# Hybrid encoder step: first gate weights split between embedding tiles, first expert's rows split first, tile counts by one scan, odd states stored from two queues

**Trace summary.** One profiled execution on the slowest core, in us unless ns is written; L12 is line 12 of the kernel. 1 busy time (PEld: TensorE's weight loads), 2 busy tenths in 40 slices (PEclk: granted clock), 3 DMA queues, 4 the chain that ended last, 5 costly groups with the idle time before them and its releaser, 6 DMA issues. The chain is left out here.

```text
span 2023.6 us, 26452 instructions
## 1 busy us (share of the span) xinstructions
PE 1904.7 (94%) x9524; PEld 1542.7 (76%) x9524; DVE 1119.5 (55%) x1385; ACT 836.0 (41%) x1018; POOL 208.2 (10%) x234
## 2 busy tenths in 40 slices
PE   6999999997999999997999898799999999999598
PEld 5888888875767777665887787578888888888486
DVE  5244433332334444325444433588888989888684
ACT  4123000010333434324222212477778787877442
POOL 1000211110000000000222000200000000110220
PEclk9999999998999999998999898799999999999799
DMA  9656011199787664683333434589999999998762
GB/s 344 226 182 237 34 67 67 44 361 297 263 287 256 234 222 170 225 296 133 140 129 115 149 123 195 238 322 395 394 401 398 400 391 398 396 398 343 278 203 78
DMA packets 122126, 497.29 MB, mean 246 GB/s; under 512 B 17728, under 2 KB 33608, under 8 KB 99272
## 3 DMA queue, kind: packets, MB, share of 16 engines
q1 hardware_dynamic: 112272, 470.27, 62.4%
q0 software_dynamic: 7200, 18.88, 2.7%
q10 hardware_dynamic: 2584, 7.21, 1.0%
HBM read 411.51 MB, written 92.14 MB: 249 GB/s over the span
## 5 line engine op out<-in xcount | busy, mean ns | idle before, releaser
L2593 DVE TENSOR_TENSOR expert_w_rounded<-arena,expert_w_rounded 128x2048 fp32r<-128x2048 f32 x126 | 282.8, 2287 | 35.9 <-ACT expert_w_rounded L2528 34.2
L162 PE MATMUL psum<-expert_w_rounded,expert_x_rounded 128*128 128x512 f32 x640 | 249.4, 390 | 0.0
L2528 ACT ACTIVATE expert_w_rounded<-arena 128x2048 fp32r<-128x2048 f32 x126 | 233.9, 1911 | 0.5 <-ACT arena L2236 0.5
L161 PE MATMUL psum<-expert_w_rounded,expert_x_rounded 128*128 128x512 f32 x504 | 202.1, 401 | 0.0
L161 PE MATMUL psum<-host_w_rounded,host_x_rounded 128*128 128x512 f32 x432 | 184.8, 428 | 16.4 <-DMA host_x_rounded<-hx_scratch 9.1
L163 PE MATMUL psum<-expert_w_rounded,expert_x_rounded 128*128 128x512 f32 x504 | 197.0, 391 | 0.0
L162 PE MATMUL psum<-host_w_rounded,host_x_rounded 128*128 128x512 f32 x432 | 172.6, 400 | 0.0
L163 PE MATMUL psum<-host_w_rounded,host_x_rounded 128*128 128x512 f32 x432 | 172.5, 399 | 0.0
L162 PEld LDWEIGHTS psum<-expert_w_rounded,expert_x_rounded 128*128 128x128 f32 x640 | 120.4, 188 | 23.2
L2528 ACT ACTIVATE first_gate_rounded<-arena 128x2048 fp32r<-128x2048 f32 x64 | 119.1, 1916 | 7.2 <-DMA arena<-w_gate_e 5.7
L161 PEld LDWEIGHTS psum<-host_w_rounded,host_x_rounded 128*128 128x128 f32 x432 | 83.5, 193 | 44.6 <-issue 18.7
(11 more groups left out here) (315 smaller groups left out, 3902.1 us busy)
## 6 DMA issues: line engine op xcount, KB each, us to landing
arena<-w_gate_e SPq DMA_DIRECT2D x32, 2048.0 KB, 15.9
arena<-w_up_e SPq DMA_DIRECT2D x32, 2048.0 KB, 16.3
arena<-w_down_e SPq DMA_DIRECT2D x32, 2048.0 KB, 14.7
host_x_rounded<-hx_scratch SPq DMA_DIRECT2D x54, 1024.0 KB, 5.4
y_scratch<-arena SPq DMA_DIRECT2D x49, 512.0 KB, 12.8
z_scratch<-arena SPq DMA_DIRECT2D x54, 256.0 KB, 5.3
arena<-w_in SPq DMA_DIRECT2D x6, 2048.0 KB, 10.5
arena<-x_all SPq DMA_DIRECT2D x18, 512.0 KB, 5.3
```

The lines of the kernel that those rows point to most:

```text
L161: nc.tensor.matmul(out, x_hi, w_hi, start=first, stop=False)
L162: nc.tensor.matmul(out, x_hi, w_lo, start=False, stop=False)
L2528: nc.scalar.activation(c.exact(his[0 if last_down(n, e) else n][:, half, :]), halves[b][n][:, half, :], ACT.Copy).then_inc(*w_hi_ready[n].inc)
L2593: nc.vector.tensor_tensor(c.exact(raw), raw, c.high(his[0 if last_down(n, e) else n][:, half, :]), ALU.subtract).then_inc(*w_lo_ready[n].inc)
```

**Timings so far.**

| what | value |
|---|---|
| time, median of 3 | 2021.46 us (2021.39 to 2029.72) |
| profiled execution | 2025.38 us, span 2023.6 us |
| TensorE busy | 1904.7 us, 94% |
| VectorE busy | 1119.5 us, 55% |
| ScalarE busy | 836.0 us, 41% |
| GpSimd busy | 208.2 us, 10% |
| granted TensorE clock, mean | 0.97 |

**Computes.**

```python
# retention_block, sample streams: the new state is an output
new_state = state * exp(log_g * T) + einsum('bjhd,bjhe->bhde', k * k_decay, v)

# hier_moe: top-1 group, then top-2 experts; rows sorted by expert
flat_e = (grp[:, None] * EXPERTS_PER_GROUP + top_i).reshape(-1)
order = jnp.argsort(flat_e)
xs = h[order // TOP_K]
sizes = jnp.bincount(flat_e, length=N_EXPERTS)
y = ragged_dot(silu(ragged_dot(xs, w_gate, sizes)) * ragged_dot(xs, w_up, sizes), w_down, sizes)
# channel_and_ple: embedding product, independent of the experts
x = x + hier_moe(...) + (p @ w_ple_proj) * sigmoid(rmsnorm(x, g_ple) @ w_ple_gate)
```

**Change tried.** The odd states are stored two by SyncE and two by ScalarE's queue. The counts of rows per expert over the tiles, eight dependent additions and one for the total, become one scan along the tiles of each expert that restarts at each expert (a factor of 0 at its first tile); the constant matrix `before` is lowered by 1, so that the scan's inclusive sums give the same ranks. The two high halves of the first gate weights are made after embedding tiles 1 and 3 in place of after tile 5, and their low halves on VectorE wait for the last embedding tile's low part. At the start of `stage_f` ScalarE and VectorE take the first expert's rows ahead of its up weights.

```diff
--- before.py
+++ after.py
@@ -184,7 +184,7 @@
     own = (i[:, None] // DEC_S % 2 == np.arange(2)[None, :])
     c["kdec_s"] = own[:, :, None] * ks[:, None, :]
     c["halfneg"] = np.full((P, 16), -0.5)
-    c["before"] = (i[:, None] < i[None, :])
+    c["before"] = (i[:, None] < i[None, :]) - 1.0
     c["ones"] = np.ones((P, P))
     c["gidx"] = np.broadcast_to(np.arange(NG), (P, NG))
     c["eidx"] = np.broadcast_to(np.arange(NE), (P, NE))
@@ -982,6 +982,12 @@
     proj_done, kv_stored = b["proj_done"], b["kv_stored"]
     rounds = [(par, hp) for par in range(2) for hp in range(2)]
 
+    def states(eng, par, some):
+        for j in some:
+            n = 2 * j + par
+            eng.wait_ge(*st_out(0, 16 * par + 8 + 2 * j + 2))
+            eng.dma_start(c.o["state_s"][n].rearrange("h d e -> d h e"), st[n]).then_inc(stored if par else even_stored, 16)
+
     @block.sync
     def _(sp):
         s.credit(sp)
@@ -1011,17 +1017,11 @@
         sp.dma_start(c.vA, c.o["v_all"].rearrange("t p n -> p t n")).then_inc(c.kv_in, 16)
         sp.dma_start(c.qz_tiles[:, 0].rearrange("p h n -> p (h n)"), row(c.qz, 0)).then_inc(*c.qz_in.inc(0))
 
-        def states(eng, par):
-            for j in range(4):
-                n = 2 * j + par
-                eng.wait_ge(*st_out(0, 16 * par + 8 + 2 * j + 2))
-                eng.dma_start(c.o["state_s"][n].rearrange("h d e -> d h e"), st[n]).then_inc(stored if par else even_stored, 16)
-
         for u in range(LEAD // KD):
             if u == LEAD // KD - 1:
                 sp.wait_ge(even_stored, 16 * DEC_B // 2)
                 H.load(sp, 1)
-                states(sp, 1)
+                states(sp, 1, (0, 1))
             H.load_rows(sp, u + 2)
             if u < LEAD // KD - 1:
                 H.store(sp, u)
@@ -1034,7 +1034,7 @@
             if u == 3:
                 sp.wait_ge(*rb_ready(last))
                 sp.dma_start(row(c.rb, NT - 1), rb.rearrange("p h n -> p (h n)")).then_inc(stored, 16)
-                states(sp, 0)
+                states(sp, 0, range(4))
         sp.wait_ge(*b["rb_stored"](6, 0))
         sp.wait_ge(*b["rb_stored"](7, 1))
         sp.wait_ge(c.consts_in, 32)
@@ -1049,6 +1049,8 @@
         nc.scalar.activation(c.exact(H.hi[0][:, 0:4]), raw[:, 0:4], ACT.Copy).then_inc(H.hi_ready, 1)
         for u in range(LEAD // KD):
             H.evict(act, u)
+            if u == LEAD // KD - 2:
+                states(act, 1, (2, 3))
 
     @block.gpsimd
     def _(pool):
@@ -2183,9 +2185,9 @@
     v, t32 = room.take(NT, NE), room.take(NT, NE)
     pick = [room.take(NT, NE) for _ in range(TOP)]
     top, first = [room.take(NT) for _ in range(TOP)], room.take(NT)
-    both, rank, base = room.take(NT, NE), room.take(NT, NE), room.take(NT, NE)
+    both, rank, upto, again = room.take(NT, NE), room.take(NT, NE), room.take(NE, NT), room.take(NE, NT)
     pg, gap = room.take(NT), room.take(NT)
-    count, extra, total, diff = room.take(NE), room.take(NE), room.take(NE), room.take(NE)
+    extra, total, diff = room.take(NE), room.take(NE), room.take(NE)
     over = Room(c, R2, KV)
     at_slot, at_block = over.take(TOP * NT, P), over.take(TOP * NT, IDS)
     grid, place = over.take(NE, 8), over.take(TOP, NT)
@@ -2247,10 +2249,10 @@
                 act.wait_ge(*gap_ready(0))
                 nc.scalar.activation(gap, gap, ACT.Exp).then_inc(*gap_exp.inc)
             evict(t)
-            if t == 5:
+            if t in (1, 3):
+                half = t // 2
                 act.wait_ge(c.expert_in[0][0], 16)
-                for half in range(2):
-                    nc.scalar.activation(c.exact(gate_hi[:, half]), gate_raw[:, half], ACT.Copy).then_inc(*gate_hi_ready.inc)
+                nc.scalar.activation(c.exact(gate_hi[:, half]), gate_raw[:, half], ACT.Copy).then_inc(*gate_hi_ready.inc)
 
     @block.gpsimd
     def _(pool):
@@ -2298,7 +2300,7 @@
         pe.wait_ge(*chosen(0))
         rows = both.rearrange("p t e -> p (t e)")
         nc.tensor.matmul(ps[:, 0, 0:NT * NE], T["before"], rows, start=True, stop=True)
-        nc.tensor.matmul(ps[:, 1, 0:NT * NE], T["ones"], rows, start=True, stop=True).then_inc(*counted.inc)
+        nc.tensor.matmul(ps[:, 1, 0:NE * NT], T["ones"], both.rearrange("p t e -> p e t"), start=True, stop=True).then_inc(*counted.inc)
         for t in range(1, 5):
             embedded(t)
         rows_transposed(6)
@@ -2338,13 +2340,12 @@
         V.tensor_tensor(both, pick[0], pick[1], ALU.add).then_inc(*chosen.inc)
         V.tensor_tensor(gap, top[1], top[0], ALU.subtract).then_inc(*gap_ready.inc)
 
+        link(V.memset(again, 1.0))
+        link(V.memset(again[:, :, 0], 0.0))
         dve.wait_ge(*counted(0))
-        seen = ps[:, 1, 0:NT * NE].rearrange("p (t e) -> p t e", t=NT)
-        link(V.memset(base[:, 0, :], 0.0))
-        for t in range(1, NT):
-            link(V.tensor_tensor(base[:, t, :], base[:, t - 1, :], seen[:, t - 1, :], ALU.add))
-        link(V.tensor_tensor(count, base[:, NT - 1, :], seen[:, NT - 1, :], ALU.add))
-        link(V.tensor_tensor(rank, base, ps[:, 0, 0:NT * NE].rearrange("p (t e) -> p t e", t=NT), ALU.add))
+        link(V.tensor_tensor_scan(upto.rearrange("p e t -> p (e t)"), again.rearrange("p e t -> p (e t)"), ps[:, 1, 0:NE * NT], 0.0, ALU.mult, ALU.add))
+        count = upto[:, :, NT - 1]
+        link(V.tensor_tensor(rank, upto.rearrange("p e t -> p t e"), ps[:, 0, 0:NT * NE].rearrange("p (t e) -> p t e", t=NT), ALU.add))
 
         link(V.tensor_tensor(grid, wide(count.unsqueeze(2), NE, 8), wide(T["blocks"][:, 0:8].unsqueeze(1), NE, 8), ALU.is_gt))
         link(V.tensor_reduce(extra, grid, AX.X, ALU.add))
@@ -2388,6 +2389,7 @@
         dve.wait_ge(*ids_done(0))
         link(V.tensor_scalar(empty, ps[:, 2, 0:NBLK], 0.0, NOWHERE, ALU.is_equal, ALU.mult))
         V.scalar_tensor_tensor(c.block_ids, ps[:, 2, 0:NBLK], -1.0, empty, ALU.add, ALU.add).then_inc(ids_ready, 1)
+        dve.wait_ge(*p_lo_ready(NT - 1))
         for half in range(2):
             dve.wait_ge(*gate_hi_ready(0, half + 1))
             V.tensor_tensor(c.exact(gate_raw[:, half]), gate_raw[:, half], c.high(gate_hi[:, half]), ALU.subtract).then_inc(*gate_lo_ready.inc)
@@ -2579,9 +2581,9 @@
                 ple_hi(3)
 
         act.wait_ge(c.ids_ready, 1)
+        rows_hi(0)
         w_hi(1, 0, 0, 0)
         w_hi(1, 0, 0, 1)
-        rows_hi(0)
         turns(act, turn)
 
     @block.vector
@@ -2631,8 +2633,8 @@
                 w_lo(1, e + 1, 1 - b, 0)
                 w_lo(1, e + 1, 1 - b, 1)
 
+        rows_lo(0)
         w_lo(1, 0, 0, 0)
-        rows_lo(0)
         w_lo(1, 0, 0, 1)
         turns(dve, turn)
 
```

**After the run.** About level: a run takes 0.46% less time than it did.

The changed kernel takes 2014.43 us (median of 6 runs, 2010.77 to 2020.0) against 2023.39 us for the kernel before (median of 6, 2019.94 to 2029.72). The ratio is 0.9954, with a 95% interval from 0.9938 to 0.997: 9.3 us less by the ratio (9.0 by the medians), where 16 us less were forecast, and 2014.43 us lies outside the forecast range of 2000 to 2012. The ratio lies within half a per cent of no change, to which the forecast gave a chance of 0.09.

The account below looks back on a forecast made before the run. The prediction took TensorE to bound the kernel, idle at two places. It summed 12.0 us from routing to the first expert, 16 us with the states' 4 us, and forecast 2005.5 us, range 2000 to 2012.

Parts of the forecast that it names:

- the room there: Routing: the gate split after tiles 1 and 3 was to delay those embedding tiles by about as much as the room there.
- the 12.0 that were summed up: Routing to first expert: 1.6 scan, 3.7 gate split, 1.9 GpSimd subtraction, 1.9 clock, 2.9 first rows, in us.
- the split and GpSimd's subtractions: Embedding tile 7: 3.7 us from the split no longer ahead of its high part, about 1.9 us off GpSimd's first subtraction.
- both places: Late first gate weights stalling ScalarE after tile 1, and the states' 4 us lost to the transfers that follow.
- strongest way to no gain: Gate weights land late, ScalarE holds back embedding tiles, the states' 4 us are lost: about 2019 us; no separate chance given.
- Two queues for the odd states: End of the sample states: ScalarE issues two of four, SyncE is through some 4 us sooner; 4 us counted.
- The scan: Routing: one scan for eight additions (1.76 us) and their neighbours saves about 1.6 us on VectorE's chain.
- 1.5 us of clock where 1.9 were forecast: Last two embedding tiles: with the gap gone they should stay at the high clock, about 1.9 us.
- Rows ahead of the up weights: First expert: its rows, taken before 3.71 us of up weights, start about 2.9 us sooner than at 1308.50.

**Why the gain is 9 us and not 16.**

**The main cause: the gate split was moved in front of work that the selection waits for.** The change lets ScalarE make the two high halves of the first expert's gate weights after embedding tiles 1 and 3, and the forecast took the delay of those tiles to be about as long as the room there. That is the step that failed. The room before was 2.75 us, TensorE's wait for VectorE ahead of the selection matmuls, less what the scan takes off VectorE's chain. The first half (1.92 us) stands in ScalarE's program ahead of tile 3's high part, and GpSimd's low part behind it takes 1.50 us beside VectorE's routing; so TensorE starts tile 3 at 19.06 us after the first routing instruction where it started at 16.33 before, and 2.73 us of the room are gone. The second half stands ahead of tile 5's high part. The transposes of tile 6 wait for that and stand just ahead of the selection in TensorE's program, which costs another 1.07 us of idle TensorE. And part of tiles 3 and 4 ran at the lower of TensorE's two clock levels, 1.2 GHz in place of 2.4. The mean granted clock in each stretch, from tile 3 to the selection (columns: stretch in us, its length, busy time and instructions of each engine, TensorE clock, DMA share, GB/s), first before, then changed:

```profile
1269.90:1278.90 9.00, 6.23 (x29) 4.88 (x29) 8.66 (x12) 4.83 (x12) 2.49 (x3) 1.00 1.03 436
```

```profile
1268.00:1276.60 8.60, 7.52 (x27) 5.78 (x28) 8.26 (x13) 4.21 (x8) 0.76 (x2) 0.82 1.01 429
```

In the changed kernel's trace the low clock follows TensorE's idle stretches ahead of tile 3 (1.07 and 1.20 us). It need not: in the kernel with the up weights put back ahead of the rows, whose instructions up to there are the same, idle stretches of 1.09 and 1.18 us were followed by matmuls at the high level, and the selection started 1.4 us sooner, at 26.32 us. In three traces with the halves after tiles 1 and 3 the selection starts at 26.32 to 27.89 us, although VectorE had its first operands by about 23.9; before it started at 25.31.

With both halves after tile 4 and nothing else altered, the selection starts at 24.04 us, the first gate product at 44.35 us in place of 49.34, and the kernel takes 2009.31 us. With both halves back after tile 5 the first gate product starts at 49.05 us. So the move as it was made gains nothing beyond the 1.4 us by which three executions of the same instructions differ at the rows' transposes, and the same split in ScalarE's idle time gains 5.0 us at the first expert, 3.6 us if the changed kernel's execution with the earliest rows is taken (transposes at 45.16 us against 41.60).

Up to the first gate product the changed kernel gains 7.5 us of the 12.0 that were summed up. Of the 4.5 us that are missing, 4.0 stand ahead of the selection, which was to start 1.6 us sooner and starts 2.4 us later. From the selection to tile 7 it gains 5.5 us, where the split and GpSimd's subtractions were put at 5.6. With both halves after tile 4 the whole is 12.5 us. That this lies so near the sum is in part luck: 1.5 us of it are the selection matmuls themselves, 2.46 us in place of 3.92, which the forecast did not count.

The forecast had named both places as its strongest way to no gain, the first for another reason: that the gate weights land late and ScalarE stalls on them. The trace shows no wait for the weights: ScalarE was idle for 0.40 us before the first half, as it was before the split in the kernel before. The time of the split itself was enough.

**Two queues for the odd states: 4 us forecast, 0.8 us in the trace of the changed kernel.** The step that failed is reading SyncE's 8.04 us of issue as work that halves with the stores. Two stores took 6.19 us and the load behind them 3.40 us (8.06 to 9.59 us together in the four traces with two queues); with the other two states not stored at all, the same two stores took 3.44 us and the load 2.47. From the first odd store to TensorE's next block it was 12.13 us before, 9.77 to 11.30 us with two queues, 7.63 us with 1 MB less. TensorE's wait was 7.28 to 7.95 us with two queues, 0.4 to 1.1 us less than the 8.37 of the one trace before. The transfers ahead are the limit: SyncE issues a load of 2 MB just ahead of the odd stores, and from 485 to 489 us the 16 DMA engines show a busy share of 1.01 in the kernel before and in the changed one. The Trainium skill says so of queues in general (DMA: Bandwidth & Descriptors, section Issuing engines are not separate DMA queues): DMAs started by several engines end up on the same 16 DMA engines, and starting them from more than one saves only the time to initiate them. The trace agrees: ScalarE's two took 1.02 us to hand over, and SyncE stayed held up.

**The scan: 1.6 us forecast, 0.57 us measured**, 12.59 to 12.02 us for the ranks. The eight additions (1.76 us) and their neighbours went, but the matmul group that counts rose from 0.65 to 1.14 us with its moving operand read across tiles, the scan took 0.76 us and the addition behind it 0.70 in place of 0.46. A scan of 32 elements took 0.22 us and one of 288 took 0.76, so 2.1 ns per further element; a two-input addition took 0.19 and 0.46 us, 1.05 ns. The Trainium skill (DVE: opcode table, instruction layouts, handler registers and perf-mode slots, section Datapath and trigger behaviour) states that the built-in scan runs at half throughput; the trace agrees, 2.1 against 1.05 ns. And 0.57 us on VectorE's chain was worth nothing where the selection waited for tile 6's transposes.

**What held.** The split no longer stands ahead of tile 7's high part, and GpSimd's last two subtractions take 0.74 us each where the two took 3.31 us beside VectorE's gate subtractions. The Trainium skill (SBUF — State Buffer, section SBUF: two separate sides) has VectorE operations with two SBUF inputs hold a port that GpSimd's reads need, for the whole instruction; the trace agrees, 0.74 us alone, 1.50 beside VectorE's routing in the changed kernel, and 2.62 for the first of the two beside its gate subtractions before. From tile 7's start to the rows' transposes it takes 7.48 us in place of 9.01, 1.5 us of clock where 1.9 were forecast. Rows ahead of the up weights are worth 2.93 us where 2.9 were forecast: 5.68 us from transposes to product with the old order put back, 2.75 us with the new. And the shift does reach the end, equal within 0.1 us over 29 experts; of these 11.8 us the last stage loses 0.7, as the two spans differ by 11.1.

**The account.** In the pair of traces the routing gives 7.2 us and the states 0.8: 8.0 us of the 9.3 measured (interval 6.1 to 12.5). The two spans differ by 11.1 us. Of that 0.9 us stood at 459 us, ahead of both places, and 3.1 us appear between 496 and 1249 us, where the change touches nothing: TensorE's busy time on the same 3960 matmuls there is 713.6 us in place of 716.5, at a mean granted clock of 0.98 in place of 0.97, so most of it is the clock. Four traces with the same instructions up to the routing start it anywhere from 1245.83 to 1249.35 us, so a part of this is the spread between executions; whether the states' change has a hand in the rest stays open.

**What to carry to other kernels.**

Before work is moved into a gap of an engine, look at what stands behind it in that engine's program and who waits for that: a split of 1.9 us ahead of a small operand delayed TensorE by 2.7 us, and with the whole split behind the last operand that the selection needs, the selection came no later than VectorE let it. Where the issue of a transfer takes many times its usual 0.3 to 0.4 us, count the transfers ahead of it before giving its share to another queue. A shorter chain pays only as far as the next event in program order that is late anyway: 0.57 us on VectorE's chain gave nothing here.

**What the runs showed that was not expected.**

The low clock moves about between executions of the same instructions. The rows' transposes came at 46.59, 45.16 and 45.23 us after the first routing instruction in three traces whose instructions up to there are the same, and the third expert at 85.19 and 83.39 us in the two of them that also share what follows. In the changed kernel's own trace the stretch after the second expert's gate product began ran at a mean granted clock of 0.85, and in the kernel before at 1.00:

```profile
1314.60:1326.00 11.40, 11.38 (x45) 9.30 (x46) 10.34 (x6) 9.13 (x7) 0.00 (x0) 0.85 0.60 227
```

```profile
1328.00:1340.00 12.00, 11.92 (x56) 10.00 (x57) 12.00 (x7) 10.01 (x7) 0.00 (x0) 1.00 0.76 294
```

TensorE stands idle for 2.66 us ahead of both, at the rows of the second expert. So differences of 1 to 2 us in one trace are within what the clock does by itself here; the 3.6 to 5.0 us of the moved split are not.
